# Memory projections ordered by token half, an earlier first evacuation, and three smaller moves, in an eight-core encoder step

### What is the reference?

```python
def memory_kv(mem, norm_mem, w_k, w_v):
    mn = rmsnorm(mem, norm_mem)                  # 256 x 1024
    k = (mn @ w_k).reshape(bsz, -1, MEM_HEADS, MEM_HEAD_DIM)
    v = (mn @ w_v).reshape(bsz, -1, MEM_HEADS, MEM_HEAD_DIM)
...
    q = l2norm(q) * (DK_A ** -0.5)
...
    o_c, c_s_new = hgrn2_recurrence(q_c, 1.0 - forget, v_c, jnp.log(forget), c_s)   # cumulated log(forget)
...
    return (jax.nn.silu(gate) * val) @ w_down, conv_new
```

### What was edited?

The matmuls of a memory slot run the first token half over both blocks, then the second. In a group's last slot the first half signals `half_pe`; a new step `half`, right behind it in the list, evacuates bank 0, and the step `post` evacuates bank 1. The first group's banks wait for `z` and `c_g` separately. The product of the log forget gate with `keep` goes from one GpSimd instruction of 128x1024 to four of 128x256 on VectorE, each ahead of its chunk's scan. The exponential of the queries' norm becomes a step of its own (`l2r`), and it and the logarithm stand later in the list. The `rest` steps of the down projection, three in each of its two groups, become one in the first and two in the second.

```diff
@@ schedule(): parts
                 got += [("part", g, n, k)] + low
+                if kind in ("w_k", "w_v") and n == LAST_SLOT[g] and k == 0:
+                    got.append(("half", g))
...
-                begin = at if kind == "w_o" and at < 2 else 2 if kind == "w_o" else at - at % 4
-                if at % 4 == 3 or n == LAST_SLOT[g] or kind == "w_o" and at < 2:
+                if kind == "down":
+                    begin, ends = (0, ()) if i == 0 else (0 if at < 8 else 8, (7,))
+                else:
+                    begin, ends = at if kind == "w_o" and at < 2 else 2 if kind == "w_o" else 0, (0, 1) if kind == "w_o" else ()
+                if at in ends or n == LAST_SLOT[g]:
...
-    fill += ... + wk[4:6] + [("l2", 4)] + wk[6:17] + [("l2q",)] + wk[17:] + [("post", G_OF[("w_k", 0)])]
+    fill += ... + wk[4:8] + [("l2", 4)] + wk[8:12] + [("l2r",)] + wk[12:17] + [("l2q",)] + wk[17:] + [("post", G_OF[("w_k", 0)])]
@@ TensorE: part
-                    for t in range(2):
-                        if begins and g > G_WK:
-
+                    t = k
+                    if n == FIRST_SLOT[g]:
+                        if g > G_WK:
                             pe.wait_ge(*post_dve.at(PREV[g], f"evac{t}"))
-                        mh, ml = (m[:, kk, t * P:(t + 1) * P] for m in (MH, ML))
-                        mm(bank(t), mh, wh, begins, False)
+                        else:
+                            pe.wait_ge(*rows_act.at(G_OF[(("z", "c_g")[t], 0)], "rows"))
+                    for j in range(2):
+                        first, last = n == FIRST_SLOT[g] and j == 0, n == LAST_SLOT[g] and j == 1
+                        at = 2 * (n - FIRST_SLOT[g]) + j
+                        wh, wl = (by_k(w, kind)[:, j, :] for w in (high_of(n), low_of(n)))
+                        mh, ml = (m[:, at, t * P:(t + 1) * P] for m in (MH, ML))
+                        mm(bank(t), mh, wh, first, False)
                         mm(bank(t), mh, wl, False, False)
-                        q = mm(bank(t), ml, wh, False, ends)
+                        q = mm(bank(t), ml, wh, False, last)
+                    if n == LAST_SLOT[g] and t == 0:
+                        q.then_inc(*half_pe.did(g, "t0"))
@@ VectorE
+            def memory(g, t):
+
+                kind, i = OUTS[g]
+                v.wait_ge(*mem_act.at(0, "exp"))
+                v.wait_ge(*((keys_loaded if kind == "w_k" else values_loaded), 16))
+                v.wait_ge(*((slot_done, LAST_SLOT[g] + 1) if t else half_pe.at(g, "t0")))
+                to = (Kn if kind == "w_k" else Vn)[:, t, i * WIDE:(i + 1) * WIDE]
+                v.scalar_tensor_tensor(to, bank(t), mstat[:, 4 + t:5 + t], to, ALU.mult, ALU.add).then_inc(*post_dve.did(g, f"evac{t}"))
...
                 if part > 4:
                     c = part - 5
-                    v.wait_ge(*hgp_pool.at(1, "lk"))
+                    both = cbT[:, :, c * P:(c + 1) * P]
+                    v.tensor_tensor(both, both, over(keepT[:, c * P:(c + 1) * P], 2), ALU.mult).then_inc(*hgp_dve.did(1, f"lk{c}"))
+                    settle(hgp_dve)
@@ ScalarE: l2
                 f(rows_q[:], bank(2), ACT.Ln, bias=EPS).then_inc(*l2_act.did(4, "ln"))
+
+            def l2r():
+
                 act.wait_ge(*l2_act.at(4, "ln"))
                 f(rows_q[:], rows_q[:], ACT.Exp, scale=-0.5, bias=LN_SCALE).then_inc(*l2_act.did(4, "exp"))
@@ GpSimd
-            def hg_prep(part):
-                if part == 3:
-                    pool.wait_ge(*hgp_act.at(1, "lf"))
-                    pool.wait_ge(keep_loaded, 16 * 3)
-                    pool.tensor_tensor(cbT[:], cbT[:], over(keepT[:], 2), ALU.mult).then_inc(*hgp_pool.did(1, "lk"))
```

More of the change, by code:

```diff
@@ L323, in schedule @@
     fill += turned("z")[0] + cg[:4] + turned("z")[1][:1] + cg[4:] + turned("c_g")[0] + wk[:2] + turned("c_g")[1][:1] + wk[2:4] + take[1] + take[2]
-    fill += turned("z")[1][1:] + turned("c_g")[1][1:] + wk[4:6] + [("l2", 4)] + wk[6:17] + [("l2q",)] + wk[17:] + [("post", G_OF[("w_k", 0)])]
+    fill += turned("z")[1][1:] + turned("c_g")[1][1:] + wk[4:8] + [("l2", 4)] + wk[8:12] + [("l2r",)] + wk[12:17] + [("l2q",)] + wk[17:] + [("post", G_OF[("w_k", 0)])]
     fill += narrow("w_k", 1) + narrow("w_v", 0) + parts("w_v", 1)
@@ L383, in schedule @@
     got = parts("down", 0)
-    n = [x[0] for x in got].index("rest")
-    out += got[:n] + late + got[n:]
+    out += got[:8] + late + got[8:]
     a, b, c = cut(parts("down", 1), 4, NF - 4)
@@ L681, in build @@
                      "up": ["silu"]}
+        half_pe = Steps(sem("half_pe"), [(g, ["t0"]) for g in range(len(OUTS)) if OUTS[g][0] in ("w_k", "w_v")])
         post_dve = Steps(sem("post_dve"), [(g, after_dve.get(OUTS[g][0], [])) for g in range(len(OUTS))])
@@ L746, in build @@
         hgp_dve = Steps(sem("hgp_dve"), [(0, ["e0", "rec", "sm", "lb", "oml", "q", "v"]),
-                                         (1, ["f", "k"] + [f"b{i}_{c}" for c in range(TILES) for i in range(2)])])
-        hgp_pool = Steps(sem("hgp_pool"), [(1, ["lk"])])
+                                         (1, ["f", "k"] + [x for c in range(TILES) for x in (f"lk{c}", f"b0_{c}", f"b1_{c}")])])
         hgp_act = Steps(sem("hgp_act"), [(0, ["e"]), (1, ["lf"])])
@@ L846, in part @@
                         pe.wait_ge(*own_pool.at(0, "own"))
-                    if PREV[g] is not None and not (kind in ("w_k", "w_v") and g > G_WK):
+                    if PREV[g] is not None and kind not in ("w_k", "w_v"):
                         pe.wait_ge(*freed(PREV[g], BANK[g]))
@@ L1313, in split, with half @@
                                        ALU.subtract).then_inc(*feed_dve.did(0, f"lo{k}"))
+            def memory(g, t):
[5 more added lines that the diff above has]
+                v.scalar_tensor_tensor(to, bank(t), mstat[:, 4 + t:5 + t], to, ALU.mult, ALU.add).then_inc(*post_dve.did(g, f"evac{t}"))
+            def half(g):
+                memory(g, 0)
             def post(g):
@@ L1320, in post @@
                     return
+                if kind in ("w_k", "w_v"):
+                    memory(g, 1)
+                    return
                 if kind not in CONV:
                     v.wait_ge(slot_done, LAST_SLOT[g] + 1)
[L1324 to L1331, removed]
                 if kind == "gates":
@@ L1809, in attention @@
                     v.tensor_copy(qT[:, 4 * h + 2 * x:4 * h + 2 * x + 2, 0:W], heads((DD, C)[x])[:, 0:2, 0:W]).then_inc(*at_dve.did(h, f"o{x}"))
-            handlers = {"pasts": pasts, "x": x_, "split": split, "post": post,
+            handlers = {"pasts": pasts, "x": x_, "split": split, "post": post, "half": half,
                         "gate_rows": gate_rows, "l2exp": l2exp, "l2q": l2q, "exps": exps,
@@ L2211, in _ @@
             handlers = {"start": start, "mem_split": mem_split, "split": split, "x": x_, "post": post, "l2": l2, "l2sq": l2sq,
-                        "l2ln": l2ln, "l2exp": l2exp, "gate_rows": gate_rows, "rg": rg, "hg_prep": hg_prep, "gda": gda, "inv": inv, "gdn": gdn, "hg": hg,
+                        "l2ln": l2ln, "l2r": l2r, "l2exp": l2exp, "gate_rows": gate_rows, "rg": rg, "hg_prep": hg_prep, "gda": gda, "inv": inv, "gdn": gdn, "hg": hg,
                         "mix_out": mix_out, "memsq": memsq, "mem": mem, "kt": kt, "att": attention,
@@ L2413, in _ @@
             handlers = {"last": last, "start": start, "consts": consts, "post": post,
-                        "store_states": store_states, "own": own, "hg_prep": hg_prep, "rg": rg, "gda": gda, "inv": inv, "gdn": gdn, "hg": hg, "low": split_low, "mem_split": mem_split, "late": late}
+                        "store_states": store_states, "own": own, "rg": rg, "gda": gda, "inv": inv, "gdn": gdn, "hg": hg, "low": split_low, "mem_split": mem_split, "late": late}
             for what, *args in SCHED:
```

### What does the profiler show before the change?

How to read it: one execution, slowest core, us unless ns; L and a number is a source line. 1 busy time by engine, 2 the same in 40 slices (tenths; PEclk the granted TensorE clock), 3 DMA queues, 4 the chain that set the end, 5 groups by cost and what they waited for, 6 DMA issues and landing times.

```text
span 405.3 us, 10821 instructions; the slowest of 8 cores (399.9 to 405.3 us)
## 1 busy us (share of the span) xinstructions
PE 380.8 (94%) x4578; PEld 281.0 (69%) x4578; DVE 211.6 (52%) x533; ACT 177.2 (44%) x364; POOL 137.0 (34%) x155
## 2 busy tenths in 40 slices
PE   1999999999979999998999989999999999999995
PEld 1867787788865567765788777676757677677673
DVE  0296989976878447666385222112321665575201
ACT  4555588689674633475705453062112110111021
POOL 1173677888355230037656967000000000000000
PEclk9999999999998999999999999999999999999999
DMA  7997613133002432389343997999999999999001
GB/s 205 311 292 254 229 59 103 54 104 85 21 2 66 133 109 68 108 278 312 98 143 105 266 386 275 334 334 316 333 346 323 323 321 343 344 314 346 15 3 39
DMA packets 23995, 82.08 MB, mean 203 GB/s; under 512 B 3270, under 2 KB 4326, under 8 KB 23820
## 3 DMA queue, kind: packets, MB, share of 16 engines
q1 hardware_dynamic: 22950, 78.56, 60.2%
q0 software_dynamic: 784, 2.82, 1.8%
q10 hardware_dynamic: 214, 0.03, 0.0%
HBM read 78.50 MB, written 2.89 MB: 201 GB/s over the span
## 4 chain that ended last, share of the span: by engine, by line
PE 78%; DVE 10%; ACT 6%; issue 3%; DMA 1%; POOL 1%; ACTq 0%; DVEq 0%
PE pg L836 61%; PE pm L836 12%; PE pg L948 2%; ACT t_tmp L1822 1%; DMA t_kvT<-in_x_dram 1%; ACT L1822 1%; DVE t_XL L1312 1%; PE pm L1135 1%; DVE t_tmp L1553 1%; DVE pg L1360 1%; DVE t_tmp L1615 1%; DVE t_past L1299 1%; ACT t_WH L1822 1%; DVE t_tmp L1551 1%; DVE t_past L1301 1%
## 5 line engine op out<-in xcount | busy, mean ns | idle before, releaser
L2236 POOL TENSOR_TENSOR t_WL<-t_raw,t_WH 128x512 fp32r<-128x512 f32 (+1 forms) x30 | 55.9, 1881 | 42.0 <-ACT t_WH L1822 41.6
L836 PE MATMUL pg<-t_more_raw,t_xw 128*32 128x128 f32 (+1 forms) x1056 | 62.2, 311 | 0.0
L836 PEld LDWEIGHTS pg<-t_more_raw,t_xw 128*32 128x32 f32 (+1 forms) x1056 | 42.4, 119 | 15.8 <-issue 5.2
L836 PE MATMUL pg<-t_XH,t_WH 128*128 128x512 f32 (+1 forms) x120 | 49.9, 416 | 0.9 <-DVE t_XL L1312 0.8
L836 PE MATMUL pg<-t_WH,t_XH 128*128 128x512 f32 x128 | 45.1, 412 | 3.8 <-DVE t_Kn L1329 1.9
L836 PE MATMUL pg<-t_XL,t_WH 128*128 128x512 f32 (+1 forms) x120 | 47.2, 394 | 0.0
L2411 POOL TENSOR_TENSOR t_yrow<-t_x_pk,t_w_final 128x384 f32<-128x384 f32 x1 | 1.0, 997 | 130.6 <-ACT t_yrow L1822 130.6
L836 PE MATMUL pg<-t_XH,t_WL 128*128 128x512 f32 x112 | 44.0, 393 | 0.0
L1822 ACT ACT_TABLE_LOAD x27 | 34.6, 1283 | 1.7 <-PEq L2538 1.3
L836 PEld LDWEIGHTS pg<-t_WH,t_XH 128*128 128x128 f32 x128 | 24.1, 188 | 10.7 <-issue 4.8
L836 PE MATMUL pg<-t_raw,t_XO 128*80 128x512 f32 (+1 forms) x64 | 28.5, 544 | 0.0
(11 more groups left out here) (328 smaller groups left out, 699.8 us busy)
## 6 DMA issues: line engine op xcount, KB each, us to landing
t_more_raw<-in_weights_dram SPq DMA_DIRECT2D x86, 512.0 KB, 13.2
t_raw<-in_weights_dram SPq DMA_DIRECT2D x48, 512.0 KB, 4.7
t_kvT<-in_x_dram SPq DMA_DIRECT2D x4, 512.0 KB, 7.3
t_tmp<-in_mem_prompt_dram SPq DMA_DIRECT2D x1, 1024.0 KB, 11.4
t_memT<-in_mem_cols_dram SPq DMA_DIRECT2D x1, 1024.0 KB, 13.5
t_Kn<-in_cache_mem_k_dram SPq DMA_DIRECT2D x1, 1024.0 KB, 6.3
t_Vn<-in_cache_mem_v_dram SPq DMA_DIRECT2D x1, 1024.0 KB, 6.5
out_dram<-t_Kn POOLq DMA_DIRECT2D x1, 1024.0 KB, 12.0
```

Source lines behind the costliest of these rows:

```text
L836: return pe.matmul(out, lhsT, rhs, start=start, stop=stop, skip_group_check=within)
L2236: q = pool.tensor_tensor(low_of(n)[:, m], buffer(n)[:, m], high_of(n)[:, m].bitcast(F32), ALU.subtract)
```

### How long did it take before?

| what | value |
|---|---|
| time, median of 3 runs (lowest, highest) | 405.95 us (405.31, 406.78) |
| the profiled execution, time | 407.27 us |
| its span on the slowest core (fastest core) | 405.3 us (399.9 us) |
| TensorE busy | 380.8 us, 94% of the span |
| VectorE, ScalarE, GpSimd busy | 211.6, 177.2, 137.0 us |
| granted TensorE clock, mean of the slowest core | 0.994 |
| chain that ended last | PE 78%, DVE 10%, ACT 6%, issue 3% |

### What happened to the run time?

Faster: a run takes 0.77% less time than it did.

The changed kernel takes 403.44 us, the median of 16 runs (401.84 to 405.63), against 406.67 us for the kernel before, also of 16 runs (405.31 to 409.64). The ratio is 0.9923, with a 95% interval of 0.9906 to 0.9941: about 3.1 us faster. On the chips of the experiments some cores ran stretches at a granted clock of 0.81 and then set the slowest core's time, so each experiment is told by its ratio and also by the mean span of its eight cores, against the kernel before on the same chip, in undisturbed runs (9 or 10 of ten for each kernel, 5 of ten for the changed kernel with moved evacuations).

A forecast was written before the change was run, and what follows sets the result against it. From about 185 us the kernel was taken as bound by TensorE's instructions and few waits; 4.2 + 0.5 + 1.6 = 6.3 us at most, taken as 4.6 us for returning waits, gave 401.4 us, range 399.4 to 404.0.

The forecast's parts named there:

- the largest term: Memory projections: most of TensorE's 4.2 us of waits for evacuations of finished groups was expected to go.
- two terms put at nothing: Later exponential of the queries' norm and gathered rest of the down projection: about zero, no listed TensorE wait of theirs.
- The evacuations: Memory projections: first half evacuated during six matmuls, second during six more; most of 4.2 us and 0.5 us goes.
- the blocking the other way round: VectorE, blocked on early evacuation and four products, holds up mixer chains by 2 us at several steps: 407.5 us; slower 0.05.
- The forecast's own caution: Of 6.3 us at most, some returns as shorter slack for the mixer chains, so 4.6 us was taken.
- The keep product: Product moved from GpSimd to VectorE: TensorE's 1.6 us wait for VectorE mostly goes; four products, estimated 0.4 us each, beside matmuls.
- The later exponential: Exponential of the queries' norm, later in the list: about zero, as TensorE has no listed wait of it.
- The down rest: Gathered rest of the down projection: about zero, as TensorE has no listed wait of it there.

### Why the forecast of the time held and three of its steps did not

The main cause of the 3.1 us is three small things, not the reordered memory projections. Put alone into the kernel before, they shorten the mean span of the eight cores by 1.2 us (the keep product on VectorE), 1.0 us (the queries' logarithm and exponential later in the list) and 0.9 us (the gathered down rest), each to about 0.4 us either way; the memory projections by token half shorten it by 0.1 us, within the noise. Together that is 3.2 us, beside the 3.1 us by which the slowest core's time fell. By the slowest core's time alone none of the four is clear of noise; the mean spans, and for each of the three the wait or the stretch that shortened, show them.

- **The total.** Forecast were 401.4 us in a range of 399.4 to 404.0 us, and 403.44 us was measured: the direction and the range held, and the forecast gain of 4.6 us is one and a half times the measured one. That the range held is in good part luck: the largest term was nearly all missing, and two terms put at nothing gave 1.9 us.
- **The evacuations: wrong.** The forecast expected most of TensorE's 4.2 us of waits for the evacuations of the memory projections, and 0.5 us for a row evacuation ahead of them, to go. It counted matmuls, six on either side of an evacuation, and took it that VectorE would be free when TensorE was ready. In the changed kernel VectorE's list holds the second evacuation of the keys behind two mixer steps of 2.10 and 0.73 us, and the first of the values behind a mixer step at 237.65 us, for whose input VectorE had stood idle for 9.33 us. TensorE waits 1.66 us and 1.48 us there. Only the 0.8 us at the output projection went wholly, and of the two waits of 0.94 us for the keys the first shrank to 0.68 us, now for GpSimd, while the second grew to 1.66 us. The 0.5 us for the row evacuation went, and 0.4 us for a GpSimd step of a mixer stands a few matmuls behind it. The forecast had named the blocking the other way round, early evacuations that hold up the mixers on VectorE and end at 407.5 us; that time did not come.
- **Nor did moving the evacuations give it.** With both evacuations put directly behind the matmuls that they read, those two waits vanish (3.2 us), but in the memory part alone the mean span falls by only 0.7 us more. In their place stand 2.6 us: 0.9 us for an evacuation behind two mixer steps and the queries' scaling, 0.6 us for GpSimd's low halves of the weights, and 1.1 us without a releaser in the profile, where the matmul follows GpSimd's write of its operand. The forecast's own caution, that some returns as shorter slack for the mixers, was right in kind and much too small. In the whole change this order gave the same time, ratio 0.992.
- **The keep product: right, a little too large.** Forecast were up to 1.6 us, from GpSimd's 2.39 us beside four slow VectorE instructions. Alone it gave 1.2 us; the wait fell from 1.6 to 0.3 us on the core that was read, and the four went from 3.80 to 2.43 us. The forecast held them against 0.47 us for two of the form, but that row was the end of a group of four that took 1.96 us, from 107.30 us. The Trainium skill, "SBUF — State Buffer", section "SBUF: two separate sides", says that GpSimd and some VectorE instructions take turns on a shared pair of ports, the later one standing still. The trace agrees so far as the four instructions shorten when the GpSimd product goes; no run here tells standing still from slow running.
- **The later exponential: wrong.** The forecast put it at about zero, because TensorE had no listed wait of it; moved alone, with the sum and the logarithm ahead of it, it gave 1.0 us. The list did hold 1.2 us for VectorE's copy of `cgT`, and what waited was the sum of the queries' squares, which the same edit moves one part (six matmuls) later; with it the wait left the list. The row was there, under the name of its releaser; the instruction that waits is what the edit moves.
- **The down rest: wrong.** The forecast put the gathered `rest` steps of the down projection at about zero, because TensorE shows no wait in the stage; alone they gave 0.9 us. But busy TensorE is not TensorE at its peak: the same matmuls take 26.92 us instead of 27.64 us with three returns fewer from the 32-token to the 64-token form, 0.24 us each. The Trainium skill, "TensorEngine Tiling (Array Packing)", section "Key Properties", says that a change of tiling mode drains TensorE. The trace agrees so far as each pair of changes costs 0.24 us; it does not show a drain as such.

What stays open is what ends the 2.0 us wait without a releaser on two cores of the changed kernel, and how much of the moved evacuations' gain the chip's clock took: the runs show both and settle neither.

### What carries over to other kernels?

A buffer whose data is finished earlier comes free only when its reader's list comes to it: before counting the matmuls that hide an evacuation, read which instructions stand ahead of it on its own engine, and which engine ends next behind the wait. Read each wait by the instruction that waits, for moving that one is a gain that the releaser's name does not show. In a stage that is busy throughout, look at where two shapes of matmul alternate; here gathering one of them was worth 0.24 us for each return saved.

### What did the runs show of the hardware?

**A short fall of TensorE's clock on some cores only.** Before the change, cores 1, 2, 6 and 7 fall to half (the lower level, 1.2 GHz) for 3.4 us near 120 us, and the other four do not. By stretch, first core 1, then core 3 of the kernel before (busy time of PE, PEld, DVE, ACT and POOL with the instructions in brackets, then granted clock, share of DMA, GB/s; PEld is TensorE's loading of weights):

```profile
116.00:120.20 4.20, 2.58 (x77) 2.24 (x76) 4.13 (x9) 1.72 (x5) 2.93 (x5) 1.00 0.00 0
120.20:123.60 3.40, 3.40 (x71) 2.42 (x70) 1.16 (x4) 0.92 (x3) 0.00 (x0) 0.51 0.03 7
...
116.00:120.20 4.20, 2.57 (x75) 1.83 (x73) 3.71 (x9) 1.81 (x5) 2.05 (x4) 1.00 0.00 0
120.20:123.60 3.40, 3.40 (x137) 2.34 (x137) 2.37 (x7) 1.31 (x4) 0.94 (x2) 1.00 0.03 7
```

Ahead of it TensorE had been waiting for the inverse in both, as busy on the one as on the other (2.58 and 2.57 us of 4.20); core 1 then issues 71 matmuls where core 3, about 1 us further in the program, issues 137. From the second matmul of the gates, near 18 us, to the end the four cores with the fall take 386.0 us in the mean (386.4, 385.6, 385.9, 386.1) and the others 384.7 us (383.9, 384.9, 385.2, 384.6), and the slowest core sets the time. In the profiled executions it comes on 18 of 40 cores of the five kernels with the product on GpSimd, and on 2 of 24 with it on VectorE (cores 0 and 6 of the changed kernel, from 130.5 and 133.7 us, each soon after a wait of 2.0 us). So part of what the keep product is worth probably lies in the clock: an estimate from these counts and the 1.3 us between 386.0 and 384.7 us is 0.5 us of the mean span, (18/40 - 2/24) x 1.3 us. The Trainium skill, "TensorE: Matmul & The Clock Gate", Part 1, says that the low clock is the default state and that activity releases it, which agrees with a fall behind waits.

**A granted clock of 0.81 that comes in pairs of cores.** In the kernel with the memory part and the moved evacuations, cores 0 and 1 stood at it for 15.1 us from 228 us, cores 4 and 5 for 7.4 us from 225 us, and the other four not at all. In the other profiled executions that show this clock, it likewise came on both cores of a pair (0 and 1, 2 and 3, 4 and 5 or 6 and 7) within about a microsecond. The Trainium skill, "TensorE: Matmul & The Clock Gate", Part 1, describes a current limit of that size that takes a whole die; here two cores of a die stood at it and two did not, and the measurement decides.
